# Conditioning blocks 11 to 15 in the first mixer's gated products, a new order for the first two Winograd units, and two state copies on another queue

### What does this kernel compute?

```python
def swiglu(h, w_in, w_out):
    gt, up = jnp.split(h @ w_in, 2, axis=-1)
    return (jax.nn.silu(gt) * up) @ w_out

def decoder_layer(x, c, ...):                      # D = 1024, D_FF = 2816
    mod = (jax.nn.silu(c) @ w_ada + b_ada)[:, None, :]      # 9 D columns: 18 blocks of 512
    sh1, sc1, gt1, sh2, sc2, gt2, sh3, sc3, gt3 = jnp.split(mod, N_MOD, axis=-1)
    h = x * (1 + sc1) + sh1
    x = layer_norm(DN_ALPHA * x + FFN_RES * gt1 * swiglu(h, ffn1_w_in, ffn1_w_out), ln1_g, ln1_b)
    h = x * (1 + sc2) + sh2
    m, new_conv, new_pool = hybrid_mixer(h, ...)   # convolution branch + pooling branch, gated merge
    x = layer_norm(DN_ALPHA * x + gt2 * m, ln2_g, ln2_b)
    h = x * (1 + sc3) + sh3
    x = layer_norm(DN_ALPHA * x + FFN_RES * gt3 * swiglu(h, ffn2_w_in, ffn2_w_out), ln3_g, ln3_b)
    return x, new_conv, new_pool

# inside hybrid_mixer
y_a = silu(layer_norm(conv(a * sigmoid(bg)))) @ w_conv_out
y_b = (pool(u_pool) * pool_scale) @ w_pool_out
merged = sigmoid(gate_a) * y_a + sigmoid(gate_b) * y_b
return merged @ w_out, new_conv, new_pool          # new states: the last 30 and 15 rows
```

### What does the change do?

Blocks 11 to 15 of the conditioning leave the ring. Before, 11 and 12 were loaded and multiplied in "o1a", 13 to 15 in "f1b"; now each goes into the front of the tile `XS`, one after the other, from the end of the first mixer's convolution on, and its product follows the gated product named in `ADA_AT`. Each load waits until TensorE has used the block before it, and the loads of `po 1`, `g6`, `co 0`, `g7` and `co 1` are issued between them. The residual input of the mixer's output stage, which uses `XS` too, waits for block 15.

The first two Winograd units of "f2a" and of "f2b" get an order of their own, with both `p1` and `p5` ahead of the first `p6`. The first "s16" snapshot has a buffer of its own in the other half's `h` tile, and ScalarE waits for the layer norm's sums only ahead of the first "s167" snapshot. The copies of the old sample states from DRAM to DRAM leave SyncE's queue in "f2a" for GpSimd's queue, behind the sixth load of "o2a".

```diff
+                self.first = other[:, 6:8, :].rearrange("p c n -> p (c n)").bitcast(F32)
             def snap(self, name, u):
-                return snap[name][u % 2][:, 0:self.H]
+                return (self.first if name == "s16" and u == 0 else snap[name][u % 2])[:, 0:self.H]
...
-        ADA_MB = {("b", 5): 16, ("a", 1): 17}
+        ADA_AT = {("ma", "b", 2): 11, ("ma", "b", 4): 12, ("ma", "b", 6): 13, ("ma", "a", 0): 14, ("ma", "a", 2): 15,
+                  ("mb", "b", 5): 16, ("mb", "a", 1): 17}
...
# TensorE, winograd
-                for u in range(FC + 1):
+                p1(0)
+                p1(1)
+                p5(0)
+                p6(0)
+                p2(0)
+                p7(0)
+                p6(1)
+                hook(0)
+                p4(0)
+                p3(0)
+                p2(1)
+                p7(1)
+                for u in range(2, FC + 1):
...
# TensorE, gated; VectorE the same
-                        if st == "mb" and (name, oc) in ADA_MB:
-                            ada(ADA_MB[name, oc], direct=xs_bf[:, 0:SLOT])
+                        if (st, name, oc) in ADA_AT:
+                            ada(ADA_AT[st, name, oc], direct=xs_bf[:, 0:SLOT])
...
# TensorE, VectorE and GpSimd: blocks 11 to 15 leave o1a and f1b
-            ffn_out(GA, "o1a", "f1a", lambda oc: ada(9 + oc // 2) if oc % 2 else None)
+            ffn_out(GA, "o1a", "f1a", lambda oc: ada(9 + oc // 2) if oc in (1, 3) else None)
...
-                if j in (2, 5, 19):
-                    ada(13 + (j + 1) // 6 - (j > 6))
...
# ScalarE, winograd
-            def winograd(q, st, behind, hook):
-                for sig, key in behind:
-                    sig.wait_ge(e, key)
-
+            def winograd(q, st, ln, hook):
...
                 for u in range(FC + 1):
-                    if u < FC:
+                    if u < FC and u != 1:
                         take_snap("s1", 1, "m1", u)
+                    if u == 0:
+                        take_snap("s1", 1, "m1", 1)
                     if u > 0:
                         hook(u - 1)
                     if u < FC:
                         take_snap("s16", 6, "hid", u)
                     if u > 0:
                         silu("s16", "c12", "z12", u - 1)
+                    if u == 0:
+                        V.wait_ge(e, ("sum", ln))
                     if u < FC:
                         take_snap("s167", 7, "hid", u)
...
# GpSimd, mixer
-                if st == "mb":
-                    P.wait_ge(e, ("conv", st, NG // 2 - 1))
-                    ada_direct(16)
+                P.wait_ge(e, ("conv", st, NG // 2 - 1))
+                ada_direct(11 if st == "ma" else 16)
                 load((st, "po", 1), wp_dr[1])
...
+                if st == "ma":
+                    P.wait_ge(e, ("ada", 11))
+                    ada_direct(12)
+                load((st, "g6"), w_in[6])
+                load((st, "co", 0), w_co[0])
+                P.wait_ge(e, ("ada", 12 if st == "ma" else 16))
+                ada_direct(13 if st == "ma" else 17)
+                if st == "ma":
+                    P.wait_ge(e, ("ada", 13))
+                    ada_direct(14)
+                load((st, "g7"), w_in[7])
+                load((st, "co", 1), w_co[1])
+                if st == "ma":
+                    P.wait_ge(e, ("ada", 14))
+                    ada_direct(15)
...
# GpSimd, o2a (taken out of SyncE's part at j == 16 of f2a)
+                if oc == 5:
+                    e.dma_start(out=ncs_d[:, :, :], in_=sconv[:, 1:30, :]).then_inc(*DM("sshift").mark(0, step=16))
+                    e.dma_start(out=nps_d[:, :, :], in_=spool[:, 1:15, :]).then_inc(*DM("sshift").mark(1, step=16))
...
# SyncE, feed
+                elif st == "ma":
+                    P.wait_ge(e, ("ada", 15))
```

More of the change, by code:

```diff
@@ L208, in emit, with __init__ @@
         class Quad:
-            def __init__(self, g, hh, tbuf, xb, yb, cb):
+            def __init__(self, g, hh, tbuf, other, xb, yb, cb):
                 self.H = (NP + SW if g.s else NP) // 2
@@ L226, in snap @@
             def snap(self, name, u):
-                return snap[name][u % 2][:, 0:self.H]
+                return (self.first if name == "s16" and u == 0 else snap[name][u % 2])[:, 0:self.H]
             def split(self, a):
                 return a.rearrange("p (t n) -> p t n", n=self.w)
-        QA = Quad(GA, h_t["a"], xs_bf, ([0, 1], [2, 3]), [6, 7], [4, 5])
-        QB = Quad(GB, h_t["b"], VS, ([0], [1]), [2], [3])
+        QA = Quad(GA, h_t["a"], xs_bf, h_t["b"], ([0, 1], [2, 3]), [6, 7], [4, 5])
+        QB = Quad(GB, h_t["b"], VS, h_t["a"], ([0], [1]), [2], [3])
         def wblock(v):
@@ L1061, in scalar_program @@
             bg.add(ln(GB, "2b", "ln2_b", 6, GB.tiles, [(V, ("cn", "mb", 15))], 4))
-            winograd(QA, "f2a", [(V, ("sum", "2b"))], lambda u: bg.step(1) if paced("f2a", u) else None)
+            winograd(QA, "f2a", "2b", lambda u: bg.step(1) if paced("f2a", u) else None)
             bg.drain()
@@ L1067, in scalar_program @@
             bg.add(ln(GA, "3a", "ln3_b", None, GA.tiles, [(V, ("lnv", "2b", 7))]))
-            winograd(QB, "f2b", [(V, ("sum", "3a"))], lambda u: bg.step(1) if paced("f2b", u) else None)
+            winograd(QB, "f2b", "3a", lambda u: bg.step(1) if paced("f2b", u) else None)
             bg.drain()
@@ L1509, in gated @@
                             token_sum(QA, "f2a", oc - 2)
-                    if st == "mb" and (name, oc) in ADA_MB:
-                        ada(ADA_MB[name, oc])
+                    if (st, name, oc) in ADA_AT:
+                        ada(ADA_AT[st, name, oc])
                     bg.step(2 if oc else 3)
@@ L1619, in vector_program @@
                 resid(GA, "o1a", "1a", oc, 2, chunk(VB, GA, oc), True)
-                if oc % 2:
+                if oc in (1, 3):
                     ada(9 + oc // 2)
@@ L1801, in gpsimd_program @@
             ffn_in(0, "f1a", hook_f1a, 2)
-            ffn_out(0, "o1a", lambda oc: load_ada(9 + oc // 2) if oc % 2 else None)
+            ffn_out(0, "o1a", lambda oc: load_ada(9 + oc // 2) if oc in (1, 3) else None)
             def hook_f1b(j):
-                if j in (2, 5, 19):
-                    load_ada(13 + (j + 1) // 6 - (j > 6))
                 if j == 21:
@@ L1990, in sync_program @@
                 bg.step(1)
-                if j == 16:
-                    e.dma_start(out=ncs_d[:, :, :], in_=sconv[:, 1:30, :]).then_inc(*DM("sshift").mark(0, step=16))
-                    e.dma_start(out=nps_d[:, :, :], in_=spool[:, 1:15, :]).then_inc(*DM("sshift").mark(1, step=16))
             bg.drain()
```

### What does the profiler show before the change?

The page is one execution under the profiler, slowest core; times in us unless marked ns, Lnnn a source line. Parts: engine busy times, 40 slices in busy tenths (PEclk is TensorE's granted clock), DMA queues, the critical chain, the costliest instruction groups (busy, mean ns, idle before and its releaser), DMA issues.

```text
span 1552.0 us, 25190 instructions; the slowest of 8 cores (1536.9 to 1552.0 us)
## 1 busy us (share of the span) xinstructions
PE 1454.4 (94%) x9341; PEld 865.2 (56%) x9410; DVE 847.2 (55%) x1223; ACT 558.1 (36%) x875; POOL 133.3 (9%) x249
## 2 busy tenths in 40 slices
PE   2999999999999999999999999997999898999995
PEld 1666666444444567766654564444788664444454
DVE  0243324465213466873377676258888335799466
ACT  1221112243112274561137456113555211555324
POOL 2001111110110000000000000000000010001000
PEclk9999999999999999999999999999999999999998
DMA  9989989979757777554567866666465956467722
GB/s 200 161 167 189 202 178 190 183 137 214 145 94 165 145 197 207 154 106 100 97 148 179 227 152 141 129 106 139 82 123 106 179 119 121 69 127 147 162 70 96
DMA packets 94984, 227.08 MB, mean 146 GB/s; under 512 B 10848, under 2 KB 36192, under 8 KB 94688
## 3 DMA queue, kind: packets, MB, share of 16 engines
q0 software_dynamic: 37072, 124.11, 49.5%
q1 hardware_dynamic: 57216, 99.22, 20.5%
q10 hardware_dynamic: 576, 2.14, 0.4%
HBM read 299.64 MB, written 40.11 MB: 219 GB/s over the span
## 4 chain that ended last, share of the span: by engine, by line
PE 81%; DMA 7%; issue 4%; DVE 4%; ACT 3%; SPq 1%; POOL 0%; DVEq 0%; ACTq 0%; POOLq 0%
PE ps L389 55%; PE ps L486 17%; PE ps L723 4%; DMA ring<-ffn_w_in 4%; PE ps L602 3%; DMA VS<-R 2%; DVE VB L1112 1%; DVE VB L1109 1%; PE ps L407 1%; SPq L1916 1%; DMA XS<-tp_dr 1%; DVE hB L1109 1%; ACT L792 1%; ACT rstd_sb L792 1%; DMA cwv<-tp_dr 1%
## 5 line engine op out<-in xcount | busy, mean ns | idle before, releaser
L389 PE MATMUL ps<-R,ring 128*128 128x348 bf16 (+1 forms) x2229 | 382.4, 331 | 10.9 <-DMA ring<-ffn_w_in 8.6
L389 PEld LDWEIGHTS ps<-R,ring 128*128 128x128 bf16 x2240 | 218.4, 98 | 168.9 <-issue 11.8
L389 PE MATMUL ps<-hB,ring 128*128 128x512 bf16 x1311 | 294.9, 382 | 10.8 <-ACT scr L792 4.2
L792 ACT ACTIVATE scr<-ps 128x1024 f32<-128x1024 f32 (+3 forms) x176 | 142.5, 810 | 382.2 <-PE ps L389 323.2
L389 PE MATMUL ps<-hA,ring 128*128 128x348 bf16 x1824 | 276.1, 310 | 4.0 <-ACT scr L792 2.1
L389 PEld LDWEIGHTS ps<-hA,ring 128*128 128x128 bf16 x1824 | 176.1, 97 | 98.4 <-issue 5.8
L389 PEld LDWEIGHTS ps<-hB,ring 128*128 128x128 bf16 x1344 | 131.4, 98 | 167.6 <-issue 16.0
L1109 DVE TENSOR_TENSOR R<-ps,scr 128x1024 bf16<-128x1024 f32 (+2 forms) x64 | 69.5, 1096 | 200.5 <-PE ps L389 162.0
L792 ACT ACTIVATE scr<-VB 128x1044 f32<-128x1044 f32 (+3 forms) x56 | 51.5, 919 | 307.5 <-DVE VB L1112 115.2
L1112 DVE SCALAR_TENSOR_TENSOR VB<-ps,modT,XS 128x1044 f32<-128x1044 f32 (+4 forms) x48 | 44.6, 931 | 88.0 <-PE ps L389 59.8
L1717 POOL DMA_DIRECT2D ring<-ffn_w_in x88 | 46.9, 538 | 436.4 <-PE ps L389 203.8
(11 more groups left out here) (211 smaller groups left out, 1694.8 us busy)
## 6 DMA issues: line engine op xcount, KB each, us to landing
ring<-ffn_w_in POOLq DMA_DIRECT2D x88, 512.0 KB, 8.6
ring<-w_in POOLq DMA_DIRECT2D x40, 512.0 KB, 8.6
ring<-ffn_w_out POOLq DMA_DIRECT2D x48, 352.0 KB, 8.1
ring<-w_ada POOLq DMA_DIRECT2D x28, 512.0 KB, 11.0
XS<-tp_dr SPq DMA_DIRECT2D x48, 288.0 KB, 4.2
tp_dr<-VS SPq DMA_DIRECT2D x32, 288.0 KB, 9.3
XS<-x_b SPq DMA_DIRECT2D x16, 512.0 KB, 9.4
VS<-R SPq DMA_DIRECT2D x128, 64.0 KB, 6.7
```

The source lines that it names most:

```text
L389: ins = e.matmul(o, lt, rt[:, c0:c0 + n], start=(k == 0), stop=(k == nk - 1))
L792: e.activation(out=out, in_=in_, func=func, bias=bias, scale=scale).then_inc(*A.mark(*keys))
```

### What were the times without the change?

| what | value |
|---|---|
| time, median of 3 runs | 1549.72 us (1548.62 to 1552.2) |
| the profiled execution: its time, and the span of its slowest core | 1553.5 us, 1552.0 us |
| spans of the 8 cores | 1536.9 to 1552.0 us |
| TensorE busy | 1454.4 us (94%), 9341 matmuls |
| VectorE, ScalarE busy | 847.2 us (55%), 558.1 us (36%) |
| chain that ended last | TensorE 81%, DMA 7%, issue 4%, VectorE 4%, ScalarE 3% |
| half a conditioning block, issue to landing (median of 28) | 11.0 us |
| half a block of `w_in`, the same (median of 40) | 8.6 us |

### What was predicted before the run?

TensorE was taken to bound nearly the whole kernel, so only its standing time could be won. The terms -4.6 - 5 - 2 - 1.5 + 2 made about -11 us, giving 1538.5 us, range 1529 to 1547.

### Did it help?

The kernel now needs 0.57% less time.

| what | before | after |
|---|---|---|
| time, median of 7 runs each | 1548.87 us | 1540.11 us |
| ratio of the times | | 0.9943 (95%: 0.9929 to 0.9958) |
| the profiled execution: its time, and the span of its slowest core | 1553.5, 1552.0 us | 1543.25, 1541.7 us |
| spans of the 8 cores | 1536.9 to 1552.0 us | 1522.0 to 1541.7 us |
| median of the 8 spans | 1544.2 us | 1529.8 us |

The kernel is 8.8 us faster (1548.87 x 0.0057), with a bound of 6.5 to 11.0 us. Some executions run slow, with the cores of one die at a lower clock (one of the seven after the change, 1777.96 us); the medians include them and the ratios leave them out, so a ratio need not be the quotient of the two medians beside it. TensorE's work is the same, 9341 matmuls, and its busy time fell by 1.8 us only, so what was won is nearly all standing time.

What follows compares the result with a forecast made beforehand.

Steps and rivals of the forecast that it cites:

- Start of "f2a": Second FFN's first Winograd stage: early snapshot and new order bring p1 of unit 2 near 1079.7 instead of 1084.3, 4.6 us won.
- Start of "f2b": The other half's Winograd stage: TensorE's 6.5 us wait for the first snapshot shortened likewise, some 5 us won.
- Issue late in "f2a": Late in f2a TensorE loses 4.2 us to issue about when the state copies run; half counted as won, 2 us.
- End of "o1a": DMA is full and TensorE stands 2 us there; two blocks fewer win 1 to 2 us, 1.5 in the sum.
- a charge of 2 us for the blocks in the first mixer: Five more blocks in ma, DMA share 0.46, each landing 11 us after issue with 14 us between products: 2 us lost.
- the strongest way to a slower kernel: In ma each block comes 4 us late behind gate weights: 20 us lost against 13 won, 1557 us; slower given 0.05.

### Why was the prediction right?

The forecast was 1538.5 us, 11 us less, with a range of 1529 to 1547; 1540.11 us was measured, 8.8 us less. The main cause is the one named first: at the start of both Winograd stages ("f2a" and "f2b", the second FFN's input products for either half of the tokens) ScalarE no longer waits for the norm's sums before it copies the first partial sums out of PSUM. On the slowest core TensorE stood 14.2 us for that copy before and 1.0 us after, and three new waits for VectorE, 6.7 us together, took back about half of that; with this new start alone, and nothing else of the change, the kernel took 0.9929 of its time (0.9902 to 0.9956), as much as with the whole change (0.9943; 0.9929 to 0.9958). The early copies alone took it to 0.9940 (0.9920 to 0.9959), TensorE's new order alone to 0.9979 (0.9956 to 1.0001), which is not clear of no gain.

Term by term:

- **Start of "f2a", forecast 4.6 us.** It measured 3.4 us (the stretch from the first product, `p1` of unit 0, to `p1` of unit 2: 20.2 to 16.8 us in the median core). Up to `p6` of unit 1 the order ran as forecast: it ended 9.1 us after the first product, and the forecast had 9.1. The release of `p3` of unit 0, by the sums, VectorE's four weight sums and two additions, came after 11.7 us; the forecast had 12.1. Two waits for PSUM banks were overlooked. `p1` of unit 1 had been taken as free to fill the wait, but its banks hold the mixer's last output until VectorE has read it (2.41 us); this cost nothing against the forecast, since `p6` came in time all the same. The norm's statistics are written to the banks of `p2`, which VectorE adds only behind its weight sums, and `p4` stands behind them until 11.7 us, where the forecast had it at 9.1; so `p3` started 0.9 us after its release. On 5 of the 8 cores two of the products from `p4` on also ran at the 1.2 GHz level (on the slowest core 1.94 and 1.85 us instead of 1.05, at a granted clock of 0.50), which the forecast left out: the stretch took 16.8 us there and 15.7 us on the other three, and with the new start alone 7 of 8 cores had 15.7 us.
- **Start of "f2b", forecast 5 us.** It measured 5.7 us (18.8 to 13.0 us, the same in all cores). Here the output product that is still in PSUM lies in other banks than `p1` of unit 1, and the norm's statistics in others than `p2`; neither stop occurs.
- **Issue late in "f2a", forecast 2 us as half of 4.2 us.** With the copies moved alone the time fell to 0.9985 (0.9974 to 0.9996), 2.3 us. The size was right by luck, for the reading behind it was not: the 4.2 us are no regular cost of which half is won. Of 48 core spans with the copies in "f2a", 7 show such a stop, of 1.4 to 4.6 us, always in the middle of the same product, and in each of the four profiles with a stop the slowest core had one. On those cores it sets the time. It did not occur in 16 core spans with the copies moved; at 7 in 48 that could still be chance. The times go the same way (11 of 19 executions over 1550 us with the copies in "f2a", 0 of 10 without), so that the copies cause it is likely and not shown.
- **End of "o1a" (the first FFN's output stage), forecast 1.5 us, and a charge of 2 us for the blocks in the first mixer ("ma").** Together they were to cost 0.5 us; the move of the blocks alone came out at 1.0008 (0.9988 to 1.0028). That the net was right is luck, for neither part was. The 2 us of standing at the end of "o1a" were those of the slowest core; the median core stood 0.4 us there. Three things were left out of the sum. The five products of 0.81 us go along with the loads, 4 us out of "o1a" and "f1b" and 4 us into "ma". The load of `po 1`, which the move puts behind the convolution, no longer runs beside the convolution's filter loads: that stage fell from 62.9 to 60.3 us, and with this load alone put later, and nothing else, the kernel took 0.9982 (0.9967 to 0.9997). And the blocks slow other transfers in "ma": the `VS<-R` transfers, for which ScalarE waits there, took 8.1 us from issue to landing instead of 4.3. On the slowest core the gated products took 125.7 us for 117.8: 4.0 us are the five products, 1.5 us a product that ran slow behind a wait of 2.23 us for ScalarE, and 2.3 us more standing, with 1.54 us for block 15, which came too late. By the two ratios (1.0008 with the later `po 1`, 0.9982 for that alone) the blocks themselves cost about 4 us, an estimate with an error of about the same size. So the forecast's charge for the blocks was of the right sign, and that it was too small rests on this estimate; the strongest way to a slower kernel, all five late by 4 us, did not come about, because only that one block was late, on that one core of the eight.

In the profiled execution the median core gained 14.4 us (1544.2 to 1529.8), the time only 8.8 us: the slowest core lost most in the mixer, 282.5 us from the gated products of "ma" to the convolution of "mb" for a median of 274.7. The spread of the cores goes with the blocks: averaged over the executions that the ratios use, the slowest core lay 8.0 us behind the median core with the whole change and 8.4 us with the blocks moved alone, but 4.4 to 6.9 us with the kernels that leave the blocks where they were. The stretch in the mixer was 270.7 to 280.2 us with the blocks moved alone, and 265.4 to 272.1 us in the four kernels of this study that left them and changed nothing in the order of these loads. That it is the DMA is shown for the slowest core, whose chain runs through a stretch of 17.33 us of `VS<-R` transfers (14.46 us before) and one of 15.11 us for the load of block 15 (none before), as far as the gated products go; in the other cores the slower landings are measured, and that they make the time is only argued.

What the moved parts gave apart, 0.9929, 1.0008 and 0.9985, makes 0.9922 when multiplied; the whole measured 0.9943. The intervals overlap, so no loss by their meeting is shown.

### What carries over to other kernels?

When an engine waits for a copy, ask what that copy waits for that its own data does not need: here a wait for sums guarded a buffer, and one more small buffer freed the first copy of each stage. When products are put forward into a wait, look up who still holds the PSUM banks that they write, for every product that is passed and for the small ones of other work between them. And work that is moved to a quiet stretch of the DMA takes its neighbours along: count which transfers meet in the new order, and which no longer do.

### What did the runs show of the hardware?

A stop for instructions. In the kernel before TensorE stopped in the middle of a product, with 4 of its 8 matmuls done:

```profile
1212.89 0.61 PE L486 MATMUL ps<-XS,ring 128*128 128x260 bf16 x4
1217.66 1.03 PE L486 MATMUL ps<-XS,ring 128*128 128x260 bf16 x4 [4.16 <-issue]
1218.48 1.94 PE L486 MATMUL ps<-XS,VS 128*128 128x260 bf16 x8
1220.21 1.94 PE L486 MATMUL ps<-hA,VS 128*128 128x260 bf16 x8
1221.94 1.63 PE L486 MATMUL ps<-hA,ring 128*128 128x260 bf16 x8
1223.41 1.05 PE L486 MATMUL ps<-hA,VS 128*128 128x260 bf16 x8
```

The trace's DMA packets show one of 16 KB on the instruction queue from 1215.2 to 1216.7 us on this core, and TensorE goes on 1 us later; in all seven stops of this kind it went on 1.0 to 1.4 us after such a packet had landed. The two state copies had been issued at 1202.4 and 1203.2 us, and the first took 19.6 us to land. On a core without the stop the packet nearest to that product had come at 1204.6 us. The stop costs more than its 4.2 us, since three products behind it took 1.94, 1.94 and 1.63 us for 1.05.

The Trainium skill, page "Runtime: NRT & Kernel Launch", section "Instruction fetch mechanics", says that an engine's instructions are refilled in blocks of 16 KiB by a DMA queue of the sequencer's own while the block before runs, and that the cost is mostly hidden. The packet size and the fixed place of the stop agree with it; 7 of 48 core spans show that it is not always hidden, at 1.4 to 4.6 us each.
